# Hybrid decoder layer on eight cores: full-array value products in sliding-window group A, banks emptied by halves, and loads, copies and k's transposes at other places

## The chip, the cores and the metric

One Trainium2 chip, eight cores, one launch. Every core works on its own 2048 prompt tokens (a quarter of one of the two prompts of 8192) and on 16 of the 128 sample sequences; nothing is exchanged. The metric is device microseconds of the slowest core.

## The reference

One layer of a decoder: one wide projection, two attention mixers with a gate each, two branch projections with merge gates, an output projection and a LayerNorm.

```python
h = x @ w_in + b_in            # q, k, v, z of mixer A; q_g, k_g, v_g (g = 0..2) and z of mixer B; g_a, g_b
q, k = rope(q), rope(k)        # first 16 of 64 dimensions of a head
# A: 16 query heads, 2 kv heads, window 128, a learned sink in the softmax denominator
o_a = softmax_with_sink(q k^T / 8) v
# B: groups B0, B1, B2 with (window, dilation) (128,1), (512,4), (2048,16), 8 query heads, 4 kv heads
o_b = sum_g softmax_g(log denominator_g) * o_g
m = sigmoid(g_a) * ((o_a * silu(z_a)) @ w_br_a) + sigmoid(g_b) * ((o_b * silu(z_b)) @ w_br_b)
y = LayerNorm(alpha * x + m @ w_out) * ln_g + ln_b
```

The sample sequences (8 new tokens each) attend to caches of 128, 128, 512 and 2048 rows, and the caches shifted by 8 rows are outputs too (`sst_*`), as are the last rows of the prompt's k and v (`pst_*`).

## The kernel before

**Stages.** The attention stage runs the groups B2, B1, B0, A one after the other, each over tiles of 128 tokens: 17 full tiles (16 of the prompt, one of the sample tokens) and the halo tiles before the core's chunk, which give k and v alone. Then the gate stage computes m for 16 chunks `c` of 128 output columns and 5 groups `n` of 3 or 4 tiles (`gate_seq`), and the output stage multiplies with `w_out` and normalises.

**The order of the attention stage** is written out by `make_plan`. Its clock is the *piece*: half of a 512-column projection over 16 k-slices, or what is about as long, some 434 pieces. Each other step is put at a piece index `i` with a priority (`put(i, prio, op=...)`; within a piece the lower priority comes first). All engines walk through the same list of steps, and each does its own part in that order, so a step that waits holds whatever stands behind it in the list on that engine. The steps that matter here:
- `P`, `Z`, `Z2`: projection pieces on TensorE (L594, L607, L616), into two banks `p_acc` in turn. VectorE empties q, k, v pieces with the bias (L968). z pieces go through three ScalarE operations (exp, ln, exp, L815 to L820) and one of VectorE (L988), `un["z"]` being those that a unit needs.
- `R`: GpSimd's rotary step on k (four small operations L1267 to L1271, cast L1241), the copy of v (L1244), the rotary step on q and its cast (L1251). At the tile's last `P` piece, priority 5.
- `X`: the load of the x tile four tiles on, into the buffer of tile n-4, when TensorE has read its last piece. Issued by GpSimd (by SyncE for full tiles of A, from a copy `xs` in bf16). At the last piece of tile n-4, priority 6, so in B2 and B1 behind that tile's `R`.
- `T`: transposes on TensorE into the bank `p_tr`: k first (`j0` None), then q; VectorE copies k's into `kT` (L994), ScalarE q's (L858).
- `QK`, `PV`: scores into `p_st`, exponential on ScalarE (L876), mask on VectorE (L1002), and three pieces later the product with v. In B the value product uses 128 columns of weights, `[v | ones]` or `[ones | v]`, so that 64 output partitions hold the products and the other 64 the sums (L696). In A it is four matmuls with 64 columns of weights, v and ones, for both halves of the output partitions (L691), so that `p_ot` holds products only and `p_den` sums only.
- `FIN`, `FINL`, `FINY`: the unit's end. In A VectorE adds the sink to the sums (`dsum`, L1091) and copies the products (`nsum`, L1092), which releases both banks (`fin_dve`); ScalarE turns the sums into reciprocals (`FINL`, L894, L900); VectorE multiplies by them (L1108) and by z (L1122). A tile of A has two units (`hf` 0 and 1) of two blocks each, 32 units and two of the sample tile. The first `PV` of the next unit waits for `fin_dve`.
- `W`: weight loads by GpSimd, four quarters each. `CL`: cache blocks for the sample tokens (GpSimd), used by `CQ` and `CP`. `CS`, `BIAS`: small tables by SyncE.

**Background copies.** The shifted caches are 80 large copies of 1 MB and 32 small ones, DRAM to DRAM, issued by ScalarE (`bg_copy`): in A at every fourth piece a large one and in between a small one, from piece a0+50 on, 20 of each; then in the gate stage one in front of each step of chunks 1 to 14 as long as there are any.

**The gate stage.** Chunk c's weights `wch` (44 slices of 128 columns) are loaded by GpSimd into one of two buffers when chunk c-2 is done, one chunk ahead. Per step TensorE computes two gates (16 matmuls each, L747, L752) and two branches (8 and 4, L763, L768), columns 512 or 384; ScalarE does the sigmoids, VectorE the products, GpSimd the sum, SyncE stores it.

## Time and profile before

| | |
|---|---|
| three timed runs | 1973.32, 1975.02, 1978.56 us; median 1975.02 |
| profiled execution | 1978.69 us |
| spans of its cores, 0 to 7 | 1960.8, 1970.1, 1976.7, 1955.7, 1973.1, 1963.8, 1972.1, 1965.8 us |
| granted TensorE clock, mean | 0.982 to 0.988 |
| TensorE busy, slowest core (2) | 1865.9 us, 94% |
| VectorE, ScalarE, GpSimd busy | 43%, 28%, 28% |
| attention stage | from 0 to some 1064 us on core 2 |
| gate stage | 1064 to 1731 us |
| output stage | 1731 us to the end |

All views are of one profiled execution, of its slowest core where no other is named. Busy time of an engine counts its instructions from start to end; matmuls overlap, so the time between two starts says more than the length of one. In lists of waits the name behind the arrow is what came last before the waiting instruction.

### The profile page before, as it was taken

Reading aid. Unit: us, or ns where it says so; the run is one execution under the profiler, and the core shown is the slowest. Engines: PE = TensorE matmul, PEld = TensorE weight load, DVE = VectorE, ACT = ScalarE, POOL = GpSimd, SP = SyncE. Lnnn points to the kernel's source line nnn. Section 1 sums busy time; section 2 is a strip of 40 time slices with the busy share of each in tenths; the row PEclk is TensorE's granted clock in tenths of the full one; section 3 lists DMA queues with packets and bytes.
Section 4 is the critical chain, followed back from the end, with each engine's and each line's share of the span. In section 5 each row is a group of like instructions: output and inputs, shape, how many; then the busy total and the mean of one; then the engine's idle time right before and its main releaser. Section 6 shows DMA issues by size and latency. Waiting matters only on the chain.

```text
span 1976.7 us, 33843 instructions; the slowest of 8 cores (1955.7 to 1976.7 us)
## 1 busy us (share of the span) xinstructions
PE 1865.9 (94%) x11613; PEld 994.2 (50%) x11754; DVE 845.2 (43%) x1412; ACT 551.0 (28%) x832; POOL 553.3 (28%) x1175
## 2 busy tenths in 40 slices
PE   5899999999999899999999999998989999999997
PEld 1344444446656565555554555554445554544443
DVE  1354555555556546666564111111111111149877
ACT  0243432223544455555564111111111111100000
POOL 3465564554444433232320111111111111100000
PEclk9999999999999999999999999999989999999999
DMA  9879799879886842777825899999989963586732
GB/s 159 137 124 161 133 178 168 137 146 186 172 159 128 173 84 66 164 164 171 175 98 185 168 155 172 170 173 185 168 151 171 171 131 80 102 264 223 244 107 85
DMA packets 78149, 305.89 MB, mean 155 GB/s; under 512 B 17696, under 2 KB 37664, under 8 KB 67232
## 3 DMA queue, kind: packets, MB, share of 16 engines
q0 software_dynamic: 30384, 124.57, 40.8%
q10 hardware_dynamic: 3584, 89.27, 22.0%
q1 hardware_dynamic: 44016, 89.89, 13.9%
q8 instruction: 99, 1.62, 0.4%
q14 instruction: 66, 0.54, 0.1%
HBM read 383.82 MB, written 131.60 MB: 261 GB/s over the span
## 4 chain that ended last, share of the span: by engine, by line
PE 75%; DMA 15%; ACT 3%; issue 3%; DVE 2%; POOL 1%; ACTq 0%; DVEq 0%; POOLq 0%; SPq 0%
PE p_acc L594 25%; PE p_o L787 12%; PE p_ga L747 9%; PE p_gb L752 9%; DMA wch<-wch 6%; PE p_acc L616 6%; PE p_ma L763 4%; DMA xT<-xt 3%; DMA m_s<-mo 3%; PE p_mb L768 2%; DMA cbk<-ck_b 2%; PE p_st L677 1%; PE p_tr L663 1%; ACT biasKV L815 1%; PE p_ot L696 1%
## 5 line engine op out<-in xcount | busy, mean ns | idle before, releaser
L594 PE MATMUL p_acc<-w,xT 128*128 128x512 bf16 (+1 forms) x2713 | 623.5, 374 | 47.8 <-DMA w<-w_b2kv 16.5
L594 PEld LDWEIGHTS p_acc<-w,xT 128*128 128x128 bf16 x2800 | 259.8, 99 | 310.3 <-issue 86.6
L1143 DVE TENSOR_TENSOR tA<-p_ma,sa 128x384 f32<-128x384 f32 (+1 forms) x80 | 48.9, 611 | 558.7 <-PE p_ma L763 558.5
L747 PE MATMUL p_ga<-xg,wch 128*128 128x384 bf16 (+1 forms) x1264 | 250.7, 352 | 21.0 <-DMA wch<-wch 21.0
L752 PE MATMUL p_gb<-xg,wch 128*128 128x384 bf16 (+1 forms) x1264 | 244.8, 347 | 0.0
L787 PE MATMUL p_o<-wo,mT 128*128 128x512 bf16 x1066 | 233.7, 379 | 2.2 <-DVE tB L1146 1.1
L876 ACT ACTIVATE PT<-p_st 128x1024 bf16<-128x1024 f32 x165 | 168.0, 1018 | 167.9 <-PE p_st L677 114.1
L1294 POOL TENSOR_TENSOR mo<-tA,tB 128x384 bf16<-128x384 f32 (+1 forms) x64 | 68.0, 1062 | 461.1 <-DVE tB L1146 356.2
L747 PEld LDWEIGHTS p_ga<-xg,wch 128*128 128x128 bf16 x1264 | 124.6, 99 | 135.1 <-issue 31.4
L616 PE MATMUL p_acc<-xT,w 128*128 128x256 bf16 x1536 | 183.5, 275 | 0.0
L752 PEld LDWEIGHTS p_gb<-xg,wch 128*128 128x128 bf16 x1264 | 123.7, 98 | 108.2
L787 PEld LDWEIGHTS p_o<-wo,mT 128*128 128x128 bf16 x1088 | 106.4, 98 | 129.4 <-issue 1.2
L1002 DVE TENSOR_TENSOR PT<-PT,maskt 128x1024 bf16<-128x1024 bf16 x165 | 120.4, 730 | 115.0 <-ACT PT L876 113.4
L616 PEld LDWEIGHTS p_acc<-xT,w 128*128 128x128 bf16 x1536 | 146.8, 99 | 26.4 <-issue 8.6
L918 ACT ACTIVATE sa<-p_ga,bfm_sb 128x384 f32<-128x384 f32 (+1 forms) x80 | 49.8, 623 | 379.9 <-PE p_ga L747 379.9
L968 DVE TENSOR_TENSOR kvf<-p_acc,biasKV 128x512 f32<-128x512 f32 (+1 forms) x90 | 57.2, 636 | 102.9 <-PE p_acc L594 80.7
L922 ACT ACTIVATE sbg<-p_gb,bfm_sb 128x384 f32<-128x384 f32 (+1 forms) x80 | 49.8, 623 | 180.7 <-PE p_gb L752 180.7
L858 ACT ACTIVATE qT<-p_tr 128x512 bf16<-128x512 f32 x85 | 51.1, 602 | 154.2 <-PE p_tr L663 154.1
L1241 POOL CAST qkb<-kvf 128x256 bf16<-128x256 f32 (+1 forms) x90 | 37.5, 417 | 201.5 <-PE p_tr L663 196.9
L968 DVE TENSOR_TENSOR qf<-p_acc,biasQ 128x512 f32<-128x512 f32 x85 | 58.5, 688 | 39.0 <-PE p_acc L594 34.4
L768 PE MATMUL p_mb<-accN,wch 128*128 128x384 bf16 (+1 forms) x316 | 70.9, 347 | 0.0
L763 PE MATMUL p_ma<-ya,wch 128*128 128x384 bf16 (+1 forms) x314 | 70.8, 347 | 0.1
(141 smaller groups left out, 1991.7 us busy)
## 6 DMA issues: line engine op xcount, KB each, us to landing
sst_b<-cache_b ACTq DMA_DIRECT2D x64, 1020.0 KB, 12.9
xT<-xt POOLq DMA_DIRECT2D x73, 512.0 KB, 9.8
wch<-wch POOLq DMA_DIRECT2D x16, 1408.0 KB, 32.3
hs<-xo SPq DMA_DIRECT2D x17, 1024.0 KB, 10.2
cbk<-ck_b POOLq DMA_DIRECT2D x16, 1024.0 KB, 14.4
y<-hs SPq DMA_DIRECT2D x16, 1024.0 KB, 5.4
sst_b<-cache_b ACTq DMA_DIRECT2D x16, 1008.0 KB, 14.8
xs<-xT SPq DMA_DIRECT2D x17, 512.0 KB, 10.7
```

What stands on the lines that cost most here:

```text
L594: mm = e.matmul(p_acc[st["bank"]][:, 0:st["w"]], lhsT=xT[n % 4][:, k, :], rhs=wslot[st["slot"]][:, k, 0:st["w"]], start=(k == 0), stop=(k ...
L616: mm = e.matmul(p_acc[st["bank"]][:, j * 256:(j + 1) * 256], lhsT=wslot[st["slot"]][:, k, cw * 128:(cw + 1) * 128], rhs=xall[:, s0:s0 + 2, ...
L747: mm = e.matmul(pg[s][0][:, 0:nn], lhsT=w[:, k, :], rhs=x[:, :, k, :], start=(k == 0), stop=(k == 15))
L752: mm = e.matmul(pg[s][1][:, 0:nn], lhsT=w[:, 16 + k, :], rhs=x[:, :, k, :], start=(k == 0), stop=(k == 15))
L763: mm = e.matmul(pg[s][2][:, 0:nn], lhsT=w[:, 32 + k, :], rhs=y, start=(k == 0), stop=(k == 7))
L768: mm = e.matmul(pg[s][3][:, 0:nn], lhsT=w[:, 40 + k, :], rhs=yb[:, k, n0:n0 + nn], start=(k == 0), stop=(k == 3))
L787: mm = e.matmul(po[b][:], lhsT=mT[n % 2][:, k, tl * 128:(tl + 1) * 128], rhs=wo[cg][:, k, :], start=(k == 0), stop=(k == 15))
L858: e.activation(out=qT[:, st["j0"] // 4, t["fi"] % 2], in_=p_tr[:].rearrange("p (a b) -> p a b", a=4), func=AF.Copy).then_inc(tr_free, 1)
L876: e.activation(out=PT[st["u"] % 2][:], in_=p_st[:], func=AF.Exp, scale=SCALE).then_inc(exped, 1)
L968: e.tensor_tensor(out=dst, in0=p_acc[st["bank"]][:, 0:st["w"]], in1=bias, op=ALU.add).then_inc(acc_free[st["bank"]], 1)
L1002: e.tensor_tensor(out=pt, in0=pt, in1=m, op=ALU.mult).then_inc(masked, 1)
L1294: e.tensor_tensor(out=mo[r % 3][:, 0:nn] if n else mT[0][:, c, :], in0=tA[s][:, 0:nn], in1=tB[s][:, 0:nn], op=ALU.add).then_inc(m_rdy, 1)
```

## The change

- The value product of A takes B's form: two matmuls of 512 columns per block with `[v | ones]` and `[ones | v]`. `p_ot` then holds products below and sums above, `p_den` the reverse.
- VectorE empties the two banks by halves of the partitions: two additions of the sink to the sums, put into the half of `dsum` where the products lie, then two products of the values with z straight from the banks; `fin_dve` is given after the fourth, `r_den` (for ScalarE) after the second. `FINY` is then one multiplication by the reciprocal. The sample tile of A is emptied by four operations instead of two. The host swaps the rows of `sinkl`.
- k's transpose of a full tile stands one piece earlier.
- `X` has priority 4.8, ahead of `R`.
- The weight loads of B1, B0 and A (all but akv, za0, za1) start at other pieces.
- Background copies in A from piece a0+10 on: 30 large and 30 small ones; in the gate stage in front of groups n = 0 to 2 of even and 0 to 3 of odd chunks 1 to 13, and three in chunk 15.
- The second part of the table `cs` waits for the sixth x tile instead of the third quarter of b2q.

```diff
-            st = put(i, 4, op="T", t=t, j0=j0, use=count["tr"])
+            at_i = i - 1 if j0 is None and t["full"] else i
+            st = put(at_i, 4, op="T", t=t, j0=j0, use=count["tr"])
...
-            put(tiles[t["n"] - 4]["x_last"]["i"], 6, op="X", t=t)
+            put(tiles[t["n"] - 4]["x_last"]["i"], 4.8, op="X", t=t)
...
-    wl = [("b1kv", 2, G["B1"], 8, None), ("b1q", 3, G["B1"], 40, None),
-          ("b0kv", 0, G["B0"], G["B2"]["p_end"] + 1, G["B2"]["tiles"][-1]["p"][-1]),
-          ("b0q", 1, G["B0"], G["B2"]["p_end"] + 12, G["B2"]["tiles"][-1]["p"][-1]),
-          ("zb", 5, G["B0"], G["B2"]["p_end"] + 30, None),
+    wl = [("b1kv", 2, G["B1"], 16, None), ("b1q", 3, G["B1"], 30, None),
+          ("b0kv", 0, G["B0"], G["B2"]["p_end"] + 22, G["B2"]["tiles"][-1]["p"][-1]),
+          ("b0q", 1, G["B0"], G["B2"]["p_end"] + 36, G["B2"]["tiles"][-1]["p"][-1]),
+          ("zb", 5, G["B0"], G["B2"]["p_end"] + 50, None),
...
-          ("aq0", 2, G["A"], G["B1"]["p_end"] + 6, G["B1"]["tiles"][-1]["p"][-1]),
-          ("aq1", 3, G["A"], G["B1"]["p_end"] + 36, G["B1"]["tiles"][-1]["p"][-1]),
+          ("aq0", 2, G["A"], G["B1"]["p_end"] + 30, G["B1"]["tiles"][-1]["p"][-1]),
+          ("aq1", 3, G["A"], G["B1"]["p_end"] + 56, G["B1"]["tiles"][-1]["p"][-1]),
...
-                    if g["isA"]:
-                        for e2 in range(2):
-                            for ptile, lhs in ((p_ot, vt[:, kv, 0, 2 * e2, :]), (p_den, ones[:, 0:64])):
-                                mm = e.matmul(ptile[64 * e2:64 * e2 + 64, :], lhsT=lhs, rhs=pt[:, e2 * 512:e2 * 512 + 512],
-                                              start=(st["b"] == 0), stop=True, skip_group_check=True)
...
+                    w = 512 if g["isA"] else 256
+                    for h in range(2 if g["isA"] else 4):
+                        cp, e2 = divmod(h, 2)
+                        mm = e.matmul((p_ot, p_den)[e2][:, cp * w:cp * w + w], lhsT=vt[:, kv, cp, e2:e2 + 2, :],
+                                      rhs=pt[:, e2 * 512 + cp * w:e2 * 512 + cp * w + w],
+                                      start=(st["b"] == 0 and cp == 0), stop=True, skip_group_check=True)
...
-                    if a0 + 50 <= piece < a1 - 24:
+                    if a0 + 10 <= piece < a1 - 24:
...
-                if 1 <= c < 15 and big:
+                if (1 <= c < 14 and n < 3 + c % 2 or c == 15 and n < 3) and big:
...
-                e.tensor_tensor(out=ds3, in0=d3, in1=sink, op=ALU.add).then_inc(r_den, 1)
-                e.tensor_copy(out=nsum[:], in_=p_ot[:]).then_inc(fin_dve, 1)
+                zz = zTA[:, t["zi"], 4 * hf:4 * hf + 4, :]
+                e.tensor_tensor(out=ds3[lo], in0=o3[hi], in1=sink[hi], op=ALU.add)
+                e.tensor_tensor(out=ds3[hi], in0=d3[lo], in1=sink[lo], op=ALU.add).then_inc(r_den, 1)
+                for z in un["z"]:
+                    e.wait_ge(acc_free[z["bank"]], z["use"] + 1)
+                e.tensor_tensor(out=n3[lo], in0=o3[lo], in1=zz[lo], op=ALU.mult)
+                e.tensor_tensor(out=n3[hi], in0=d3[hi], in1=zz[hi], op=ALU.mult).then_inc(fin_dve, 1)
...
-                e.tensor_tensor(out=nsum[:], in0=nsum[:], in1=dsum[:], op=ALU.mult).then_inc(r_num, 1)
...
+                dst = ytile[t["fi"] % 2][:] if hf == 1 else ya0[:, :, cols]
+                ds3 = dsum[:].rearrange("p (a b) -> p a b", a=4)
+                e.tensor_tensor(out=dst, in0=n3, in1=ds3, op=ALU.mult).then_inc(y_done, 1)
+                return
...
-            e.wait_ge(w_in[1][2], 16)
+            e.wait_ge(x_in[1], 32)
```

## Rows read from the trace of the kernel before

**Rows 1.** The page, part 1: busy time, share of the span, instructions.
```profile
PE 1865.9 (94%) x11613; PEld 994.2 (50%) x11754; DVE 845.2 (43%) x1412; ACT 551.0 (28%) x832; POOL 553.3 (28%) x1175
```

**Rows 2.** The list of cores: span and mean granted TensorE clock.
```profile
core 2: 1976.7 us, clock 0.983
...
core 4: 1973.1 us, clock 0.982
```

**Rows 3.** Waits of TensorE, core 2, whole span: us in total, times, longest.
```profile
PE p_ga L747 <- DMA wch<-wch: 21.0, 5, 7.9
...
PE p_acc L594 <- DMA xT<-xt: 14.2, 4, 5.7
PE p_cu L713 <- DMA cbk<-ck_b: 8.0, 3, 3.7
PE p_tr L663 <- DVE kT L994: 7.7, 7, 2.1
```

**Rows 4.** By line: first and last start, gate (L747) and output (L787) matmuls.
```profile
L747 PE MATMUL p_ga<-xg,wch x1264: 326/326/634, 1064.2 to 1724.8; 128*128 128x384 bf16 x110, 128*128 128x512 bf16 x71
...
L787 PE MATMUL p_o<-wo,mT x1066: 377/379/379, 1730.8 to 1965.1; 128*128 128x512 bf16 x178
```

**Rows 5.** Timeline, TensorE, gate stage: start, length, engine, line, operation, count [idle before].
```profile
1439.29 6.44 PE L747 MATMUL p_ga<-xg,wch 128*128 128x512 bf16 x16 [7.88 <-DMA wch<-wch]
...
1465.91 3.62 PE L747 MATMUL p_ga<-xg,wch 128*128 128x512 bf16 x16
1469.36 3.62 PE L752 MATMUL p_gb<-xg,wch 128*128 128x512 bf16 x16
```

**Rows 6.** Windows: busy us (instructions) of each engine, granted clock, DMA share, GB/s.
```profile
700.00:1064.00 364.00, 345.38 (x2590) 203.25 (x2604) 212.61 (x454) 200.87 (x334) 100.56 (x207) 1.00 0.59 139
1100.00:1140.00 40.00, 39.89 (x218) 21.32 (x219) 6.11 (x10) 6.17 (x10) 6.01 (x6) 1.00 0.88 178
...
1620.00:1660.00 40.00, 37.46 (x188) 18.69 (x188) 6.12 (x10) 5.07 (x8) 6.01 (x6) 0.96 0.28 60
```

**Rows 7.** The page, parts 3 and 6: the copies' queue, and the wch loads.
```profile
q10 hardware_dynamic: 3584, 89.27, 22.0%
...
wch<-wch POOLq DMA_DIRECT2D x16, 1408.0 KB, 32.3
```

**Rows 8.** Timeline of TensorE around one value block of group A.
```profile
747.21 1.89 PE L594 MATMUL p_acc<-w,xT 128*128 128x512 bf16 x8
749.03 0.41 PE L691 MATMUL p_ot<-PT,vt 128*64 128x512 bf16 x2
...
749.59 1.90 PE L594 MATMUL p_acc<-w,xT 128*128 128x512 bf16 x8
```

**Rows 9.** The same view around one value block of B0.
```profile
607.68 0.27 PE L696 MATMUL p_ot<-PT,vt 128*128 128x256 bf16 x1
...
608.12 0.28 PE L663 MATMUL p_tr<-maskt,qkb 128*128 128x128 bf16 x2
```

**Rows 10.** Timeline of VectorE: a unit of group A; B1 sample emptied by halves.
```profile
742.94 0.68 DVE L1092 COPY nsum<-p_ot 128x512 f32<-128x512 f32 x1
...
286.00 0.68 DVE L1073 TENSOR_TENSOR sampNB<-p_ot,sampNB 64x512 f32<-64x512 f32 x1 [1.83 <-PE p_den L696]
286.70 0.69 DVE L1074 TENSOR_TENSOR sampDB<-p_ot,sampDB 64x512 f32<-64x512 f32 x1
```

**Rows 11.** Timeline of TensorE in group A: two starts after a wait or release.
```profile
744.39 0.41 PE L691 MATMUL p_ot<-PT,vt 128*64 128x512 bf16 x2
...
828.89 1.67 PE L594 MATMUL p_acc<-w,xT 128*128 128x512 bf16 x7 [0.70 <-ACT qT L858]
```

**Rows 12.** Timelines in B2: two rows of GpSimd, one of TensorE.
```profile
139.81 0.60 POOL L1199 DMA_DIRECT2D xT<-xt  x1
...
144.82 0.40 POOL L1241 CAST qkb<-kvf 128x256 bf16<-128x256 f32 x1 [2.14 <-PE p_tr L663]
...
156.94 2.35 PE L594 MATMUL p_acc<-w,xT 128*128 128x512 bf16 x8 [3.56 <-DMA xT<-xt]
```

More of the change, by code:

```diff
@@ L166, in make_plan @@
         for j0 in [None] + (list(range(0, g["nqc"], 4)) if t["full"] else []):
-            st = put(i, 4, op="T", t=t, j0=j0, use=count["tr"])
+            at_i = i - 1 if j0 is None and t["full"] else i
+            st = put(at_i, 4, op="T", t=t, j0=j0, use=count["tr"])
             count["tr"] += 1
             t["tr"].append(st)
-            t["tr_at"].append(i)
+            t["tr_at"].append(at_i)
             i += gap
@@ L512, in build_program @@
                     n_fs += 1
-                    un["fs"] = n_fs
+                    un["fs"] = un["num"] = n_fs
                     un["y_before"] = y_last
@@ L687, in pe_attention @@
                     pt, kv = PT[st["u"] % 2], st["kt"]["kv"]
-                    if g["isA"]:
-                        for e2 in range(2):
-                            for ptile, lhs in ((p_ot, vt[:, kv, 0, 2 * e2, :]), (p_den, ones[:, 0:64])):
-                                mm = e.matmul(ptile[64 * e2:64 * e2 + 64, :], lhsT=lhs, rhs=pt[:, e2 * 512:e2 * 512 + 512],
-                                              start=(st["b"] == 0), stop=True, skip_group_check=True)
-                    else:
-                        for h in range(4):
-                            cp, e2 = divmod(h, 2)
-                            mm = e.matmul((p_ot, p_den)[e2][:, cp * 256:cp * 256 + 256], lhsT=vt[:, kv, cp, e2:e2 + 2, :],
-                                          rhs=pt[:, e2 * 512 + cp * 256:e2 * 512 + cp * 256 + 256],
-                                          start=(st["b"] == 0 and cp == 0), stop=True, skip_group_check=True)
+                    w = 512 if g["isA"] else 256
[4 more added lines that the diff above has]
+                                      start=(st["b"] == 0 and cp == 0), stop=True, skip_group_check=True)
                     mm.then_inc(pv_done, 1)
@@ L1061, in dve_finish @@
                         e.wait_ge(sink_exp, 1)
-                    e.tensor_copy(out=sampNA[:, 4 * hf:4 * hf + 4, :], in_=o3)
-                    e.tensor_tensor(out=sampDA[:, 4 * hf:4 * hf + 4, :], in0=d3, in1=sink, op=ALU.add).then_inc(fin_dve, 1)
+                    N, D = (v[:, 4 * hf:4 * hf + 4, :] for v in (sampNA, sampDA))
+                    e.tensor_copy(out=N[lo], in_=o3[lo])
+                    e.tensor_tensor(out=D[lo], in0=o3[hi], in1=sink[hi], op=ALU.add)
+                    e.tensor_copy(out=N[hi], in_=d3[hi])
+                    e.tensor_tensor(out=D[hi], in0=d3[lo], in1=sink[lo], op=ALU.add).then_inc(fin_dve, 1)
                 elif g["name"] == "B2":
@@ L1107, in dve_gate @@
             if g["isA"]:
-                e.tensor_tensor(out=nsum[:], in0=nsum[:], in1=dsum[:], op=ALU.mult).then_inc(r_num, 1)
-            else:
-                e.tensor_tensor(out=nsum[0:64, :], in0=nsum[0:64, :], in1=recB[0:64, :], op=ALU.mult)
-                e.tensor_tensor(out=nsum[64:128, :], in0=dsum[64:128, :], in1=recB[64:128, :], op=ALU.mult).then_inc(r_num, 1)
-            e.wait_ge(r_num, un["fs"])
+                if hf == 1 and un["ys"] > 1:
+                    e.wait_ge(y_stored[t["fi"] % 2], 16 * (un["ys"] - 1))
+                dst = ytile[t["fi"] % 2][:] if hf == 1 else ya0[:, :, cols]
+                ds3 = dsum[:].rearrange("p (a b) -> p a b", a=4)
+                e.tensor_tensor(out=dst, in0=n3, in1=ds3, op=ALU.mult).then_inc(y_done, 1)
+                return
+            e.tensor_tensor(out=nsum[0:64, :], in0=nsum[0:64, :], in1=recB[0:64, :], op=ALU.mult)
+            e.tensor_tensor(out=nsum[64:128, :], in0=dsum[64:128, :], in1=recB[64:128, :], op=ALU.mult).then_inc(r_num, 1)
+            e.wait_ge(r_num, un["num"])
             for z in un["z"]:
                 e.wait_ge(acc_free[z["bank"]], z["use"] + 1)
-            zz = (zTA if g["isA"] else zTB)[:, t["zi"], 4 * hf:4 * hf + 4, :]
-            if g["isA"] and hf == 1:
-                if un["ys"] > 1:
-                    e.wait_ge(y_stored[t["fi"] % 2], 16 * (un["ys"] - 1))
-                dst = ytile[t["fi"] % 2][:]
-            else:
-                dst = ya0[:, :, cols] if g["isA"] else yb[:, :, cols]
-            e.tensor_tensor(out=dst, in0=n3, in1=zz, op=ALU.mult).then_inc(y_done, 1)
+            e.tensor_tensor(out=yb[:, :, cols], in0=n3, in1=zTB[:, t["zi"], 0:4, :], op=ALU.mult).then_inc(y_done, 1)
         units_of = {g["name"]: [un["no"] for un in units if un["t"]["g"] is g] for g in GROUPS}
@@ L1574 @@
     for g in range(8):
-        sinkl[:, g] = sk[e_ * 8 + g]
+        sinkl[:, g] = sk[(1 - e_) * 8 + g]
     common = {"bfm": bfm, "sinkl": sinkl,
```

## The prediction

> **What bounds the kernel now.** I read the page first: TensorE is busy for 94% of the span [rows 1]. So the time is TensorE's instruction stream plus its holes, and an edit counts only if it shortens the stream on TensorE or closes a hole. The second view is the list of cores: the metric is the slowest core, core 2 at 1976.7 us with core 4 at 1973.1 [rows 2]. The profiled execution took 1978.69 us, 2.0 more than core 2's span, and the median of the three timed runs is 1975.02, 3.7 below that execution; I sum on 1978.7 and take 3.7 off at the end. The third view is who TensorE waits for on core 2 [rows 3]: 21.0 us for weight chunks wch in the gate stage, 14.2 for x tiles, 8.0 for cache blocks, 7.7 for VectorE's copy of k's transpose.
>
> The gate stage holds the largest hole. It runs from 1064.2 to the first output matmul at 1730.8 [rows 4], 666.6 us. Undisturbed, sixteen matmuls of 512 columns take 1469.36 - 1465.91 = 3.45 us [rows 5]. One chunk c has 44 matmuls per token group over 17 tiles (4.25 x 512 columns): 44/16 x 3.45 x 4.25 = 40.3 us; sixteen chunks less the first group done before (9.5) are 635.5. The excess is 31.1 us: 22 of waiting, 9 of slow clock. After a wait of 7.88 us the next sixteen take 6.44 us instead of 3.6, half speed, 1.2 instead of 2.4 GHz [rows 5]; a hole costs its length and about a third to a half again.
>
> **The change, part by part.** (1) Background copies. Today one copy of 1 MB goes out in every gate step of chunks 1 to 12, five per 40 us; the DMA share is 0.88 in the first such chunk and 0.28 where no copy is left [rows 6], and a wch load issued 40 us ahead needs 32.3 us in the median to land [rows 7]. The change sends 30 instead of 20 large copies in group A (from piece a0+10) and 3 or 4 per chunk, 50 left for the gate stage. The queue of the copies uses 22.0% of the span for 89.27 MB, so 4.9 us of all engines per MB [rows 7]. A chunk's own traffic is 0.28 x 40 = 11 us; with five copies 36 (the waits push it past 40 with the queue behind), with four 31, with three 26. I take the wch holes as gone but for 2 us: -29 on core 2. Bounds: 0 (something else holds wch up) to -31. In group A the DMA engines are busy 0.59 of the time [rows 6], so ten more copies (49 us of engine time in 364) are covered there; if that cover fails, they delay x tiles, a hole or two of the size met under (5).
>
> (2) Value products in group A. A block is now four 512-column matmuls into half the columns each. They do not run one after the other: from the first's start, 749.03, to the next instruction, 749.59, pass 0.56 us [rows 8], though four times 3.45/16 is 0.86 [rows 5]. So halving the number does not save 0.43. In B0, where the full array is used, the same amount of output takes 608.12 - 607.68 = 0.44 us [rows 9], and the eight matmuls before A's block take 1.82 instead of 8 x 0.2156 = 1.73 us [rows 8]. The saving is 0.12 + 0.09 = 0.21, for 66 blocks 14 us.
> The Trainium skill, TensorEngine Tiling, Overview, has tiles of half the width that work independently, up to twice as fast; alone, that speaks against this edit, which would then save nothing. Its section Tiling Modes adds that a change of mode drains the engine, and that is the size left above; the trace bears out both.
>
> (3) Emptying the banks. Before: two VectorE operations of 0.68 us before the banks are released, two after. Now four on half the partitions, then one. Half the partitions do not halve the time: 0.68 and 0.69 us, started 0.70 apart [rows 10]. So the banks are released 1.5 us later (2.8 instead of 1.3), ScalarE's logarithm starts 0.7 later, the last part is one operation and a gap shorter, and VectorE works 0.6 us more per unit. VectorE is busy for 212.61 of 364 us in the stage [rows 6], so its sum is not the limit; what is queued behind the emptying (bank evacuations for the projection, masks) has 2 us and more. The next unit's first value product waits for the release. Today's gap is 0.77 us for the first of the 31 such pairs (743.62 to 744.39, [rows 10, 11]); for 25 it is 2.0 or more, for six under 1.5. (I went through the ends of L1092 and the starts of L691 for all 32 units.) These six come to lie late by 3.7 us in sum. The later logarithm also pushes ScalarE's z work and exponentials, whose chain ends last once or twice per pair of tiles, as the 0.70 us at 828.89 [rows 11]. These chains start at TensorE, so what TensorE gains inside them it waits out: per pair 0.7 + 2 x 0.21, in seven pairs 8 us, less 2 for holes that it refills. Net of (2) and (3): -14 + 3.7 + 6 = -4; bounds -14 (all hidden) and +6.
>
> (4) k's transpose one piece earlier. The kT waits are seven, 7.7 us [rows 3]: k's cast lies on VectorE behind an emptying of four operations. One piece (1.7 us) earlier it goes ahead of it. -6, bounds 0 and -9 with the clock.
>
> (5) x tiles ahead of the rotary step (4.8 before 5) on GpSimd. Today the load at 139.81 is issued after the whole rotary step, and TensorE stands 3.56 us for it until 156.94 [rows 12]. The buffer is free when TensorE has read the old tile, one piece and two attention blocks, some 3.6 us, before. Of the 14.2 us in four waits [rows 3] the head has the longest, 5.7; the other 8.5 with their slow clock are 12; together with the weight loads moved out of the way I take -8. The other side: k's rotary step, which waited for nothing, now waits for the end of the tile's last piece. Then come the issue (0.6), four small operations and a cast (2 us); the transposes want it two pieces and an attention block, 4 us, later. Covered by about 1.5 us, as GpSimd today even waits 2.14 us for TensorE before that cast [rows 12].
>
> (6) Weight loads later: they leave the stretches in which x tiles and B1's caches come late. Of the cache holes (8.0 us, [rows 3]) the longest, 3.7, hangs on a buffer freed late and stays; the others with their clock are 6, I take -4. All are issued 22 pieces and more ahead of use, a piece being 1064.2/434 = 2.45 us, so 50 us and more. (7) The table cs later and the first x loads 3 us earlier in a head where the DMA engines are full: -1.
>
> Sum on core 2: 1978.7 - 29 - 4 - 6 - 8 - 4 - 1 = 1926.7. Core 4 starts 3.6 lower; the x and cache holes differ from core to core and core 2 has the most to lose, so the slowest may then be another: I add 1, to 1927.7. Less 3.7: **1924 us**, 2.6% less.
>
> **The rivals.** A: the wch holes are not the copies' doing, or only half. Then 29 becomes 10: 1943. For it: even with five copies the median load lands in 32.3 us, within the 40 [rows 7]. Against: the DMA share, 0.88 with copies and 0.28 without [rows 6]. B: emptying on the path. If VectorE's 1.5 us hits not six but most pairs, TensorE loses (1.5 + 0.2) per unit less the slack: with the 2.0 to 2.8 us there now it needs a queue of 1 us ahead of it, 20 units x 1 = 20 us: 1944. C, the slower side: GpSimd. If k's rotary step comes late in B2 and B1, each of their 34 full tiles stalls TensorE. The cover is 1.5 us; it decides from the point where the lateness passes 1.5 us plus 54/34 = 1.6 with the clock. At 2 us late beyond the cover and 1 of clock it costs 100: 1924 + 100 = 2024. Against: the 2.14 us of idle time in [rows 12]. D: everything at the good bound: -31, -14, -9, -12, -6, -2 on core 2: 1901. E: the change does not do what it says, as the copies only move the congestion to group A: the gate gain 29 is paid back by ten x holes of 3 us: 1950 to 1975.
>
> **How the numbers follow.** Forecast 0.66, A 0.10, B 0.08, D 0.10, E 0.04, C 0.02. The forecast's own range is 1912 to 1938. The range 1905 to 1948 takes in A and B and half of D. A change of less than 0.3% (6 us) cannot be told from none. Faster by more: all but C and half of E, 0.96; same 0.02; slower 0.02.
>
> **What would show it.** Right: no wch among the waits, wch landing in 20 us or less, gate stage about 638 us; L691's place taken by two 512-column matmuls, 0.44 to the next instruction; kT gone from the waits; x waits halved; new short waits of TensorE for VectorE's emptying in group A, under 6 us. Wrong: wch waits of 10 us and more (A), group A not shorter than today (B), waits of the transposes for GpSimd in B2 (C).

## The result, and the profile after

The changed kernel takes 1965.96 us in the median of 13 runs (1959.91 to 1971.46), the kernel before 1975.02 in as many runs beside it: ratio 0.9949, 95% interval 0.9927 to 0.9971. It is faster by 0.5%, not by the 2.6% forecast, and 1966 lies outside the range 1905 to 1948. The profiled execution took 1959.91 us, the fastest of the 13. Some executions of every kernel here show a lower granted clock on half of the cores and take longer; all medians and ratios, here and below, are of the others.

The page, part 1; against [rows 1] TensorE has 4.5 us less to do, VectorE 27 more.
```profile
PE 1861.4 (95%) x11622; PEld 1003.8 (51%) x11622; DVE 872.0 (45%) x1448; ACT 551.3 (28%) x832; POOL 548.7 (28%) x1175
```

The list of cores holds what the page hides, against [rows 2]:
```profile
core 0: 1936.2 us, clock 0.989
core 1: 1958.1 us, clock 0.985
core 2: 1950.1 us, clock 0.987
core 3: 1933.1 us, clock 0.989
core 4: 1956.7 us, clock 0.985
core 5: 1933.6 us, clock 0.991
core 6: 1954.6 us, clock 0.986
core 7: 1932.1 us, clock 0.991
```
Of each two neighbouring cores (0 and 1, 2 and 3, and so on) one is done at 1932 to 1936 us and the other 17 to 23 later; this holds in all 13 runs, with 14 to 36 us between the two, and which of them it is changes. Four cores have nearly what was forecast. The metric takes one of the others.

So I cut each core's span at the same marks (the first copy of k's transpose in a group, the first gate matmul, the first output matmul) and give mean, least and most of the eight cores, in us. Column A is thus group A up to the gate stage; what lies ahead of the first mark, the head, is 34.4 us before and 34.3 after.

```
                      B2                 B1                 B0                 A                  gate               output
before                233.6 231-238      176.9 176-180      239.2 237-242      372.3 372-374      664.7 656-669      246.1
after                 228.7 226-235      172.2 172-172      235.9 234-239      379.5 371-390      647.6 646-650      246.1
after, cores 1 2 4 6  231.1              172.2              236.2              387.4              646.9              246.1
```
In the mean the gate stage gives 17.1, the B groups 12.9, and group A takes 7.2 back; on one core of each pair it takes 15.

TensorE's waits on core 1, the slowest, whole span (us in total, times, longest), against [rows 3]:
```profile
PE p_cu L709 <- DMA cbk<-ck_b: 8.3, 3, 4.3
PE p_acc L608 <- DMA w<-w_za: 7.8, 1, 7.8
PE p_ot L692 <- DVE nsum L1096: 6.4, 5, 1.9
PE p_ga L743 <- DMA wch<-wch: 5.7, 1, 5.7
...
PE p_tr L664 <- DVE kT L990: 5.1, 4, 4.5
PE p_acc L595 <- DMA xT<-xt: 4.6, 2, 2.7
```
The waits for wch went from five to one, those for x tiles from four to two. New are w_za (the weights of mixer A's z) and nsum (the release of the value banks, 0.4 us before).

**The start of group A.** Timelines of core 1: TensorE, and the five large copies that ScalarE's queue issues meanwhile (first and last):
```profile
708.17 2.29 PE L608 MATMUL p_acc<-xT,w 128*128 128x128 bf16 x20 [7.84 <-DMA w<-w_za]
```
```profile
679.64 0.64 ACTq L546 DMA_DIRECT2D sst_b<-cache_b  x1
...
701.28 0.52 ACTq L546 DMA_DIRECT2D sst_b<-cache_b  x1
```
Windows of core 1 before (first fence) and after; the DMA share is the last figure but one:
```profile
660.00:710.00 50.00, 45.77 (x393) 30.16 (x391) 23.66 (x49) 20.53 (x33) 21.81 (x51) 1.00 0.82 158
710.00:760.00 50.00, 47.73 (x403) 29.11 (x402) 28.92 (x65) 28.79 (x51) 16.01 (x30) 1.00 0.26 56
```
```profile
660.00:710.00 50.00, 40.22 (x338) 25.73 (x337) 22.48 (x48) 17.73 (x30) 21.56 (x49) 0.93 1.02 183
710.00:760.00 50.00, 46.87 (x349) 30.35 (x347) 29.86 (x62) 25.93 (x44) 10.26 (x21) 0.93 0.75 172
```
The loads of za, issued by GpSimd from 656 on, share full DMA engines with the copies. TensorE stands 7.8 us until 708.2; the granted clock is at half, 1.2 GHz, from 703.4 to 717.1; at 805.6 a cache block is 4.3 us late. Which load is late differs among the four slow cores: core 6 waits 7.8 us for za too, cores 2 and 4 only 1.8 and 0.4 us. There it is cache blocks that come late (5.5 us in two waits at 703 and 705 on core 2, 5.4 us at 711 on core 4, and some 4.6 us on both near 800). Their waits for cache blocks, core 2 and core 4, whole span:
```profile
PE p_cu L709 <- DMA cbk<-ck_b: 15.3, 6, 4.7
...
PE p_cu L709 <- DMA cbk<-ck_b: 14.0, 4, 5.4
```

**The end of B2.** Timelines of VectorE and TensorE on core 4; then the tile's view of biasQ, core 4 and core 5:
```profile
261.12 0.69 DVE L964 TENSOR_TENSOR kvf<-p_acc,biasKV 128x512 f32<-128x512 f32 x1 [8.87 <-DMA biasQ<-bias_b]
...
264.41 0.59 PE L664 MATMUL p_tr<-maskt,qkb 128*128 128x128 bf16 x4 [5.26 <-DVE kT L990]
```
```profile
DMA to landing us min/median/max: 19.7/19.7/19.7
...
DMA to landing us min/median/max: 9.2/9.2/9.2
```
Group B1's biases are issued on SyncE's queue from 240.5 on. On core 5 they land in 9 us, on core 4 in 20, when VectorE has wanted them for nearly 9 and k's cast stands behind it. In this execution core 1 (18.8 us) is late in the same way and core 6 (15.1 us) by less; on cores 2 and 3 they land in 11.2 and 9.9 us and B2 takes 226 us.

**The gate stage.** Windows of core 2 (first) and a timeline of core 1, against [rows 5, 6]; then the page's queue and loads, against [rows 7]:
```profile
1100.00:1140.00 40.00, 40.00 (x219) 21.28 (x218) 6.11 (x10) 6.24 (x10) 5.58 (x7) 1.00 0.62 160
1140.00:1180.00 40.00, 40.00 (x219) 21.24 (x217) 5.89 (x10) 6.24 (x10) 5.95 (x6) 1.00 0.44 113
```
```profile
1637.06 6.08 PE L743 MATMUL p_ga<-xg,wch 128*128 128x512 bf16 x16 [5.73 <-DMA wch<-wch]
1642.97 3.62 PE L748 MATMUL p_gb<-xg,wch 128*128 128x512 bf16 x16
```
```profile
q10 hardware_dynamic: 3584, 89.27, 15.3%
...
wch<-wch POOLq DMA_DIRECT2D x16, 1408.0 KB, 14.5
```
A load of weights lands in 14.5 us instead of 32.3. The one wait left is chunk 15's: its load goes out at 1623.74 in the first step of chunk 14, and TensorE wants it at 1631.3, 7.6 us later.

**Group A's inside.** One unit on core 5, TensorE and VectorE, against [rows 8, 10]:
```profile
892.51 0.38 PE L692 MATMUL p_ot<-PT,vt 128*128 128x512 bf16 x1 [0.44 <-DVE nsum L1096]
892.73 0.38 PE L692 MATMUL p_den<-PT,vt 128*128 128x512 bf16 x1
892.94 1.89 PE L595 MATMUL p_acc<-w,xT 128*128 128x512 bf16 x8
```
```profile
889.45 0.69 DVE L1091 TENSOR_TENSOR dsum<-p_ot,sinkexp 64x512 f32<-64x512 f32 x1
890.16 0.68 DVE L1092 TENSOR_TENSOR dsum<-p_den,sinkexp 64x512 f32<-64x512 f32 x1
890.87 0.68 DVE L1095 TENSOR_TENSOR nsum<-p_ot,zTA 64x512 f32<-64x512 f32 x1
891.57 0.69 DVE L1096 TENSOR_TENSOR nsum<-p_den,zTA 64x512 f32<-64x512 f32 x1
```
The block takes 0.43 us to the next instruction, the emptying 2.8, both as forecast.

### The profile page after: what moved, and what is told of

It is laid out like the page before. It is cut to its first block, busy times and chain, and to the rows that moved or that the text cites. A ratio compares the mean times of both kernels' runs of the same rounds, so it can differ in the third digit from the quotient of the medians.

```text
span 1958.1 us, 33724 instructions; the slowest of 8 cores (1932.1 to 1958.1 us)
## 1 busy us (share of the span) xinstructions
PE 1861.4 (95%) x11622; PEld 1003.8 (51%) x11622; DVE 872.0 (45%) x1448; ACT 551.3 (28%) x832; POOL 548.7 (28%) x1175
## 3 DMA queue, kind: packets, MB, share of 16 engines
q10 hardware_dynamic: 3584, 89.27, 15.3%
## 4 chain that ended last, share of the span: by engine, by line
PE 83%; DMA 7%; ACT 3%; DVE 3%; issue 2%; POOL 1%; ACTq 0%; DVEq 0%; SPq 0%; POOLq 0%
PE p_acc L595 25%; PE p_o L783 12%; PE p_ga L743 12%; PE p_gb L748 12%; PE p_ma L759 6%; PE p_acc L617 6%; DMA cbk<-ck_b 3%; PE p_mb L764 3%; PE p_st L678 2%; PE p_ot L692 1%; PE p_den L692 1%; PE p_tr L664 1%; DMA xT<-xt 1%; ACT biasKV L811 1%; DMA w<-w_b2kv 1%
## 5 line engine op out<-in xcount | busy, mean ns | idle before, releaser
L595 PE MATMUL p_acc<-w,xT 128*128 128x512 bf16 (+1 forms) x2800 | 632.1, 373 | 33.8 <-DMA w<-w_b2kv 17.8
L1200 POOL DMA_DIRECT2D xT<-xt x73 | 40.9, 561 | 156.8 <-PE p_acc L595 141.9
L692 PE MATMUL p_ot<-PT,vt 128*128 128x256 bf16 (+1 forms) x264 | 73.9, 300 | 6.4 <-DVE nsum L1096 6.4
## 6 DMA issues: line engine op xcount, KB each, us to landing
wch<-wch POOLq DMA_DIRECT2D x16, 1408.0 KB, 14.5
cbk<-ck_b POOLq DMA_DIRECT2D x16, 1024.0 KB, 10.8
```

The costliest lines, as they stand in the source:

```text
L595: mm = e.matmul(p_acc[st["bank"]][:, 0:st["w"]], lhsT=xT[n % 4][:, k, :], rhs=wslot[st["slot"]][:, k, 0:st["w"]], start=(k == 0), stop=(k ...
L692: mm = e.matmul((p_ot, p_den)[e2][:, cp * w:cp * w + w], lhsT=vt[:, kv, cp, e2:e2 + 2, :], rhs=pt[:, e2 * 512 + cp * w:e2 * 512 + cp * w + w],
```

## The experiments

All lengths are cut at the marks above. Where nothing else is said, theory 1 is this: the changed kernel's parts work as forecast, but on one core of each pair full DMA engines make other loads late, and that core sets the time. `a0` is the first piece of group A, `a1` its end.

```
                          B2            B1           B0           A             gate          output   median, ratio to before (95%)
copies later              230.4 225-239 172.3        235.1        390.9 383-401 647.0         246.1    1974.43  1.0014 (0.9992-1.0036)
copies alone              232.9 231-235 176.6        237.9        380.0 372-389 648.3         246.1    1973.63  1.0011 (0.9994-1.0029)
no copies edit            231.7 226-241 172.4        235.6        371.4 371-374 659.8 649-668 246.1    1965.85  0.9966 (0.9948-0.9984)
value alone               233.3 231-236 176.2        238.2        361.5 361-362 659.4         246.1    1962.21  0.9947 (0.9930-0.9965)
bias early                227.1 226-228 172.2        236.1        380.8 371-393 647.7         246.1    1956.50, 1965.92 (two runs)
copies to output          227.1 225-229 172.2        236.5        371.4 370-372 644.3         294.1    1989.64  1.0082 (1.0059-1.0104)
weights alone             233.3 229-236 174.8        235.1        372.2         661.9         246.1    1969.4 (one run)
x alone                   232.7 228-240 174.6        237.5        372.1         659.1         246.1    1965.16 (one run)
copies spread             227.2 225-229 172.2        236.6        371.4 371-373 647.3         246.1    1942.05  0.9840 (0.9809-0.9871)
order of chunks           227.1 226-228 172.2        236.3        371.8 371-373 638.8 639-639 246.1    1931.43  0.9783 (0.9746-0.9820)
value and emptying        232.3 230-236 176.3        238.1        377.4 377-380 660.6         246.3    1973.99 (one run)
kT alone                  231.1 228-233 177.7        238.3        370.6 369-372 660.3         246.2    1970.22 (one run)
products of before        227.4 226-229 172.2        235.8        370.5 370-371 638.7         246.2    1930.11  0.9795 (0.9755-0.9835)
kT late                   230.2 228-233 174.9        236.0        376.3 375-380 638.8         246.4    1940.07 (one run)
thin from first           227.0 225-229 172.2        236.5        371.5 371-374 638.8         246.2    1932.76 (one run)
```

**1. The copies alone, and all but the copies.** On the kernel before:
```diff
-                    if a0 + 50 <= piece < a1 - 24:
+                    if a0 + 10 <= piece < a1 - 24:
...
-                if 1 <= c < 15 and big:
+                if (1 <= c < 14 and n < 3 + c % 2 or c == 15 and n < 3) and big:
```


> The kernel before, with only the two edits to the copies (start at a0+10, 3 or 4 per chunk in the gate stage). Theory 1: the stretch of group A's tiles 3 to 8 goes from 136.7 us on all cores to 150 to 155 on about four, the gate stage from 656 to 669 us to 646 to 650; together the time falls by 0 to 6 us, to 1969 to 1975. Theory 2: the stretch stays at 136.7 us on all cores, and the time falls by 17 to 20 us, to 1955 to 1958.

The same two edits taken out of the changed kernel:

> The changed kernel with the copies as before (from a0+50, five per chunk of the gate stage): all the rest of the change. Theory 1: no wait for w_za, tiles 3 to 8 of group A 136.8 us on all cores, the gate stage back at 656 to 669 us with its waits for wch; the time is 2 to 8 us under the kernel before (what the shorter B groups give), 1967 to 1973. Theory 2: the waits for w_za stay, and the time is 5 to 12 us above the kernel before.

Theory 1 holds. With the copies alone, group A's tiles 3 to 8 take 151.4 to 154.1 us on cores 0, 2, 5 and 6 and 136.4 to 136.5 on the others; without them 137.1 or 137.2 everywhere, and no wait for w_za. What the two edits gain in the gate stage (16.4 in the mean) they lose at the start of group A on just the cores that set the time: the ratio is 1.0011.

**2. When the copies start.** On the changed kernel:
```diff
-                    if a0 + 10 <= piece < a1 - 24:
-                        if piece % 4 == 0 and big:
+                    if a0 + 26 <= piece < a1 - 24:
+                        if (piece % 4 == 0 or piece % 24 == 1) and big:
```


> The changed kernel, with the 30 large copies of group A sent from piece a0+26 instead of a0+10 (one more in every 24 pieces, so that their number stays the same) and the small ones from there too. Theory 1 (the copies take DMA time from the loads of za, which are issued with the first pieces of group A): TensorE's wait of 7.8 us for w_za on cores 1, 2, 4 and 6 goes, the stretch of group A's tiles 3 to 8 takes 136.8 us on all cores instead of 152 to 155 on four, the time falls by 13 to 20 us, to 1946 to 1953. Theory 2 (the loads of aq0 and aq1, moved 24 and 20 pieces closer to group A, do it): the wait stays on one core of each pair, the stretch stays at 152 to 155 us and the time within 4 us of 1966.

The wait for w_za went, and the kernel became slower, as neither theory has it. (The 7.8 us that the text gives to four cores are those of cores 1 and 6; see the start of group A above.) Tiles 3 to 8 take 141 to 150 us on all eight cores, with cache blocks late by 7 to 16 us in all, and a store is late too. Core 5, VectorE and a window:
```profile
983.44 0.69 DVE L1116 TENSOR_TENSOR ytile<-nsum,dsum 128x512 bf16<-128x512 f32 x1 [20.50 <-DMA ya_s<-ytile]
```
```profile
900.00:940.00 40.00, 38.81 (x279) 24.25 (x277) 27.01 (x57) 20.99 (x36) 12.14 (x26) 1.00 1.03 186
```
Thirty copies in fewer pieces keep the engines full for 120 us (the windows on both sides have 0.96 and 0.97); a store of ytile, issued at 942.63, is not done 40 us later, VectorE stands 20.5 us for its buffer and TensorE 17.2 behind it. So my theory of the start was too narrow. What decides is whether the engines are full, and then what is wanted soonest after its issue (has the shortest lead) is late: za, cache blocks, biases, this store.

**3. The biases earlier.**
```diff
-        put(GROUPS[gi]["first_piece"] - 4, 9, op="BIAS", g=GROUPS[gi], t=GROUPS[gi]["tiles"][0])
+        put(GROUPS[gi]["first_piece"] - (24 if gi == 1 else 4), 9, op="BIAS", g=GROUPS[gi], t=GROUPS[gi]["tiles"][0])
```


> The changed kernel, with the loads of group B1's biases issued 24 pieces ahead of the group instead of 4. On the late core of a pair they land 18.8 to 22.7 us after their issue, VectorE waits 8.9 to 11.8 us for them, and TensorE waits 5.5 to 8.2 us for k's transpose behind VectorE; on the early core they land in 7.6 to 10.5 us and nothing waits. Theory 1 (the late landing is what makes group B2 longer on the late core): that wait of TensorE goes, B2 takes 225 to 229 us on all cores instead of 226 to 228 on one and 234 to 240 on the other, and the median falls by 6 to 10 us, to 1956 to 1960. Theory 2 (the late core of a pair is behind in the DMA queues as a whole, and what is late is only the first thing that shows): another wait of the same size takes its place (x tiles, weights, cache blocks), and the median stays within 3 us of 1966.

B2 takes 225.9 to 227.9 us on all eight cores and nothing takes the wait's place: theory 1 for B2. Whether the median follows is not shown: its two runs took 1956.50 and 1965.92 us, one in the range of each theory. Group A still takes 370.7 to 393.0 us, and in the profiled execution, the longer one, it sets the slowest core (1963.9).

**4. Which edit makes the biases late.** The kernel before with only the weight loads moved (the list `wl` of the change), then with only the x loads ahead of the rotary step:
```diff
-            put(tiles[t["n"] - 4]["x_last"]["i"], 6, op="X", t=t)
+            put(tiles[t["n"] - 4]["x_last"]["i"], 4.8, op="X", t=t)
```


> The kernel before, with only the weight loads at their new pieces. The prediction gave this 4 us by the cache holes, together with part of the 8 for x tiles. Theory 1 (the moved weight loads take B1's queue free): B1 takes 172 to 174 us instead of 175.6 to 179.9 on all cores, B2 stays at 231 to 238. Theory 2 (they shift DMA load into the end of B2 and make the biases land late): the biases of B1 land in 18 us and more on the late cores, B2 2 to 8 us longer there.

> The kernel before, with only the x loads ahead of the rotary step on GpSimd. The prediction gave this 8 us, by shorter waits for x in B2. Theory 1 (the early loads close these waits): B2 takes 225 to 229 us instead of 231 to 238, B1 stays at 175 to 180. Theory 2 (it was the weight loads that left room for x): B2 stays within 2 us of the kernel before.

The weight loads give B1 2.1 and B0 4.1 in the mean and leave B2 alone (biases in 8.8 to 17.4 us). The x loads split the pairs: B2 takes 227.7 to 231.2 us on five cores, but 235.2, 239.1 and 240.0 on three, and on the last two the biases land in 21.0 and 20.5 us (before: 7.7 to 15.1 over all cores). Both are single runs.

**5. Room for the copies.** On the kernel of 3:
```diff
-                        if piece % 4 == 0 and big:
+                        if piece % 4 == 0 and piece >= a0 + 50 and big:
...
-                if (1 <= c < 14 and n < 3 + c % 2 or c == 15 and n < 3) and big:
+                if 1 <= c < 13 and n < 4 and big:
...
+                for c in big[:0 if i < 2 else 1 if i < 8 else 2]:
+                    bg_copy(e, big.pop(0))
```


> The kernel of the early biases, with the large copies laid out anew: 20 in group A from piece a0+50 as in the kernel before, 4 per chunk in chunks 1 to 12 of the gate stage (48), none beside the load of chunk 15, and the last 14 in the output stage, where the DMA share is 0.2 in its second half. Theory 1 (copies cost time only where the DMA engines are full): tiles 3 to 8 of group A take 137 us on all cores, the gate stage 638 to 644 us (no half clock after a wait for chunk 15), the output stage stays at 246: no core over 1940, median 1930 to 1942, 33 to 45 us under the kernel before. Theory 2 (every MB has its price wherever it goes): output stage longer by 5 us or more, or cores that wait for other loads; 1945 to 1962.

Up to the output stage nearly everything came as theory 1 has it; only the wait for chunk 15's weights stayed (2.4 to 4.3 us) though no copy goes out beside them. Then, on core 1:
```profile
1808.68 43.07 PE L783 MATMUL p_o<-wo,mT 128*128 128x512 bf16 x192 [24.91 <-DMA mT<-m_s]
...
1877.36 22.97 PE L783 MATMUL p_o<-wo,mT 128*128 128x512 bf16 x92 [25.61 <-DMA mT<-m_s]
```
The loads of mT are issued one token group ahead of their use. With copies in flight beside them the latest lands after 52.0 us; in the changed kernel the latest needs 15.6. The next kernel keeps the copies away from them and thins those at group A's start:
```diff
+                    if a0 + 18 <= piece < a1 - 16:
+                        if (piece % 4 == 0 and piece >= a0 + 50 or piece % 8 == 1 and piece < a0 + 50) and big:
...
+                if (1 <= c < 13 and n < 4 or c == 15 and n < 3) and big:
...
+                for c in big[:0 if i < 12 else 2]:
```


> The kernel of the early biases with another layout of the large copies: in group A one per 8 pieces from piece a0+18 to a0+50, one per 4 from there to a1-16 (26 in all), 4 per chunk in chunks 1 to 12, none in 13 and 14, 3 in chunk 15, and the few left after the last loads of the output stage (its tiles from 12 on). The output stage with 14 copies from its tile 2 on took 284 to 301 us instead of 246, with TensorE waiting up to 25.6 us for mT; all before it was on time. Theory 1 (a copy costs nothing where the engines have room and no load is due soon): tiles 3 to 8 of group A take 137 to 140 us on all cores, the gate stage 643 to 646 us, the output stage 246 to 248: no core over 1942, median 1932 to 1944. Theory 2 (group A has no room before a0+50, however thin the copies): tiles 3 to 8 take 145 us or more on one core of each pair, median 1946 to 1960.

The median is 1942.05: as theory 1 has it, but for the gate stage, 647.3 instead of 643 to 646. The cores end at 1928.8 to 1940.2 us, and group A takes 370.6 to 373.1 on all of them.

**6. Chunk 15's lead.**
```diff
-        gate_seq = [(c, n) for c in range(14) for n in range(NG)] + [(c, n) for n in range(NG) for c in (14, 15)]
+        gate_seq = [(c, n) for c in range(14) for n in range(NG)] + [(14, 0)] + [(c, n + 15 - c) for n in range(NG - 1) for c in (14, 15)] + [(15, NG - 1)]
```
(and the loads of wo one step later)

> The same, and the last two chunks of the gate stage interleaved one token group later, so that the weights of chunk 15 are issued two steps (16.7 us) ahead of their use instead of one (9.5 us). If the remaining hole of the gate stage is that load's short lead, the wait of 4 to 6 us and the half clock after it go, and the gate stage takes 636 to 638 us, 7 to 9 us less than in the kernel without this edit. If the load lands late whatever its lead (the copies' doing), the gain is under 3 us.

The gate stage takes 638.6 to 639.1 us on all cores, 8.5 less, with no wait for wch and no half clock in it. This kernel beats both: 1931.43 us in four runs, 2.2% under the kernel before; below it is called the clean kernel. Its fastest and its slowest core:
```profile
core 6: 1922.9 us, clock 0.992
core 7: 1930.0 us, clock 0.990
```

**7. Group A's products and their emptying.** The kernel before with the full-array product but the old emptying (the second product multiplies with ones alone, so group A's output is not the attention's), then with the emptying by halves as well:
```diff
-                    if g["isA"]:
-                        for e2 in range(2):
-                            for ptile, lhs in (...):
+                    w = 512 if g["isA"] else 256
+                    for h in range(2 if g["isA"] else 4):
+                        ... lhsT=(ones[:] if g["isA"] and e2 else vt[:, kv, cp, e2:e2 + 2, :]) ...
```


> The kernel before, with only the value product of group A on the full array: two matmuls of 512 columns into 128 partitions, emptied by the two operations of before. The second one multiplies with ones in all 128 columns, so group A's output is not the attention's. The prediction had 0.21 us for each of 66 blocks, 14 us; from its first tile with attention to the first gate matmul group A took 372.1 us. If that sum stands and none of it is waited out, group A takes 358 us (1961 in all). If most of it is waited out at the chains over ScalarE and VectorE, as the net result of the change suggests (370.5 to 373), it takes 366 or more here too, and the emptying by halves costs little of its own.

> The kernel before, with the value product of group A on the full array and the emptying by halves, nothing else. With the value product alone, group A took 361.4 us from its first tile with attention to the first gate matmul, against 372.1. If the emptying by halves is what gives this back, as the changed kernel with the old copies (371.1) suggests, it takes 370 to 372.5 here too. If it was k's transposes or the x loads that cost time in group A, it takes 362 to 366 here.

TensorE's waits in group A, 700 to 1070 us: value alone, core 0; with the emptying, core 2.
```profile
PE p_st L672 <- ACT PT L871: 7.8, 8, 2.4
PE p_acc L594 <- DVE zTA L983: 5.1, 7, 1.1
PE p_tr L663 <- DVE kT L989: 4.1, 3, 2.1
```
```profile
PE p_st L672 <- ACT PT L871: 12.0, 8, 2.4
PE p_ot L691 <- DVE nsum L1095: 5.6, 6, 1.9
PE p_tr L663 <- DVE kT L989: 5.2, 4, 3.2
```
The product alone takes 10.8 us off group A, between the two theories; the emptying by halves puts 15.9 on, and 377.4 lies above both of its ranges. Of the 15.9 the waits for exponentials, for the banks (0.4 us before) and for kT show 4.2, 5.2 and 1.1. The rest, some 5 us, fits the clock: in group A it is granted at half for 3.4 us on every core with the product alone and for 13.7 to 19.7 with the emptying, and half of the 10.3 us and more in between is 5 us and more. By the same records TensorE's busy time in group A grows by 5.6 us in the mean of the cores, for the same matmuls.

**8. k's transposes, and what hides what.**
```diff
+            at_i = i - 1 if j0 is None and t["full"] else i
```


> The kernel before, with only k's transposes one piece earlier. The prediction gave 6 us by seven waits of TensorE for kT, 7.7 us in sum. If they go and nothing takes their place, B2, B1 and B0 together take 4 to 7 us less than before on undisturbed cores (B2 231 to 233, B1 174 to 175.6, B0 237 to 238), at no cost in group A. If k's rotary step on GpSimd comes too late for the earlier transposes, waits for qkb appear and the sum is the same or longer.

> The kernel with the interleaved chunks (1931.4 us), with group A's value products and its emptying as in the kernel before. Theory 1 (what the full array saves, the emptying by halves takes back): group A takes 369 to 371 us from its first tile with attention to the first gate matmul, as with k's transposes alone (370.3), against 371.5 to 373 in the kernel with both, and the median is 1929 to 1932. Theory 2 (in the whole the two edits still save some of the predicted 4 us, since other waits are gone): group A takes 374 or more, and the median is 1934 or more.

> The kernel with the interleaved chunks, with k's transposes at their old piece. On the kernel before, the value products and the emptying gave 376.9 us of group A with the transposes at the old piece. If the transposes' place is what hides part of the emptying (k's cast no longer stands behind it on VectorE), group A takes 375.5 to 378 here and 1 to 3 us more fall on the B groups, 1935 to 1940 in all. If not, group A stays at 371 to 373.

Alone the transposes give 1.7 us in group A, 2.5 in B2 and 0.9 in B0. The three B groups together gain 2.6, not the 4 to 7 expected, though the kT waits go from 7.7 us to 0.6 on seven cores. In B1 something takes their place: the wait for kT (1.7 us) is gone, but TensorE waits for an x tile on all eight cores (2.1 to 5.8 us) where the kernel before has such a wait on four (1.5 to 3.2), and B1 takes 177.7 instead of 176.9. In the clean kernel, where x tiles and weights are moved too, the old piece of the transposes costs 3.1 in B2, 2.7 in B1 and 4.5 in group A, 9.0 in the mean span (one run). And there products and emptying are worth nothing: without them group A takes 370.5 instead of 371.8 and the median is 1930.11 instead of 1931.43, the intervals of the ratios overlapping.

**9. Start or rate.** On the clean kernel; the two theories are of this run alone:
```diff
-                    if a0 + 18 <= piece < a1 - 16:
-                        if (... or piece % 8 == 1 and piece < a0 + 50) and big:
+                    if a0 + 10 <= piece < a1 - 16:
+                        if (... or (piece - a0) % 8 == 2 and piece < a0 + 50) and big:
```


> The kernel with the interleaved chunks, with the copies in group A from piece a0+10, as in the changed kernel, but large ones only every 8 pieces until a0+50. Theory 1 (the start is what hurts: the loads of za are still in flight at a0+10): TensorE waits 4 us or more for w_za on some core, tiles 3 to 8 take 145 us or more there. Theory 2 (the rate is what hurts, one large and one small copy per 4 pieces beside the group's own loads): 136.8 us on all cores, as with the start at a0+18, and no core over 1933.

Theory 2, the rate: tiles 3 to 8 take 137.0 to 137.8 us with the start of the changed kernel and half its rate of large copies, and w_za is waited for by 0.6 us at most. Core 1:
```profile
660.00:710.00 50.00, 48.26 (x426) 32.57 (x425) 25.82 (x55) 22.34 (x41) 22.62 (x51) 1.00 0.98 183
710.00:760.00 50.00, 45.61 (x345) 29.17 (x343) 32.46 (x68) 26.94 (x46) 14.05 (x28) 1.00 0.58 134
```

## Why the prediction was wrong

**(1) Copies: here it failed.** "In group A the DMA engines are busy 0.59 of the time, so ten more copies are covered there": the 0.59 is the mean from 700 us on, and the stretch in which the copies now begin lies ahead of it (679.6 us on core 1), beside the loads of za. Core 1 of the kernel before, which issues these loads from 670 to 692:
```profile
680.00:690.00 10.00, 10.00 (x67) 5.58 (x66) 6.88 (x12) 3.82 (x5) 5.08 (x13) 1.00 1.04 216
690.00:700.00 10.00, 10.00 (x60) 5.46 (x59) 4.92 (x9) 2.48 (x4) 5.29 (x11) 1.00 1.06 195
700.00:710.00 10.00, 10.00 (x109) 6.65 (x107) 2.99 (x9) 4.89 (x8) 4.60 (x11) 1.00 0.54 103
```
One large copy per four pieces is more than is left there; one per eight is not (experiment 9). The price was not "a hole or two of the size met under (5)" but 15 us on one core of each pair, four of eight, and the slowest sets the time. That the changed kernel moves its copies out of one full stretch into another was rival E, given 0.04; its size (1950 to 1975) was right, its place (x tiles) was not. The gate stage was right in kind: -29 was forecast for core 2, it got 666.6 - 646.0 = 20.6. The rest is chunk 15's load: core 2 waits 2.4 us for it in the kernel before and 5.0 in the changed one, and the wait stays when no copy goes out in chunks 13 to 15 (4.3 us on core 1 in experiment 5). With it mended the stage takes 638.8, as forecast for the mended stage (638).

**(2) and (3) Products and emptying.** Forecast -14, +3.7, +6, net -4. Measured on the kernel before: -10.8 and +15.9, net +5.1; in the clean kernel with the transposes earlier +1.3. The products came as priced: 0.43 us for a block instead of 0.44, and of 66 x 0.21 = 14 about 3 are waited out at ScalarE and zT, which is the 7 x 2 x 0.21 in the forecast's chains. The emptying was mis-sized, and with it the sign of the net: what the sum gives to it (3.7 for tight units, 7 x 0.7 for chains, less 2) is some 7 us, and it costs 15.9. Rival B had 20 us for it, by waits at the banks in most units; there are six such waits, as in the forecast, and they are 5.2 us where 3.7 was forecast. What costs more stands behind them: the later exponentials and k's transposes add 5.3, and the slower clock some 5. The prediction has a hole cost "its length and about a third to a half again", but its sum for group A has no such term.

**(4) Transposes.** Forecast -6. On the kernel before they give 4.3 over the four groups (2.5 in B2, 0.9 in B0, 1.7 in A, and B1 0.8 longer, behind x tiles); in the clean kernel 9.0, as there they also hide part of the new emptying (group A takes 376.3 without them). The kT waits go as forecast; how much that gives depends on what stands behind them.

**(5) x tiles.** Forecast -8. Waits for x on core 2 fell from 14.2 us to 6.0, so the mechanism holds. But the earlier loads make the biases late on some cores, two of eight with this edit alone and one of each pair in the changed kernel with the old copies (19.0 to 22.7 us there, 8.4 to 10.5 on the others). With the biases earlier too, B2 goes from 233.6 to 227.1, 3.1 of it by the transposes, and the x loads alone give B1 2.3: some 5.7 in place of 8. Which transfer is next in line for a full queue is what I did not ask, though I asked it of GpSimd's instructions, where nothing happened (rival C).

**(6) and (7).** Weight loads: -4 forecast, 6.2 in B1 and B0 (one run). The head: -1 forecast, 34.4 to 34.3 in the mean, nothing; the table cs was not moved by itself in any run.

**+1 for the slowest core.** I allowed 1 us for another core being slowest. The mean span fell by 23.0, the slowest core's by 18.6 and the median of the runs by 9. With the biases issued earlier, the copies thinned at group A's start and a few of them left to the end of the output stage, and the last two chunks interleaved, the kernel stands at 1931.4. That is inside the range, but it is another kernel than the one forecast. Copies, x tiles, weights and transposes remove the holes they were meant to; what was wrong is what the moved copies and loads run into, and the price of the emptying.

## What to carry to other kernels

A transfer moved into a stage is covered by the DMA share of the windows it lands in, not by the stage's mean; take windows of 10 to 40 us and list every load, store and bias in them with its lead. In an eight-core kernel read every core before the sum: a gain on four cores is none. An edit on an engine that is "only" 43% busy is priced by what stands behind it, best by running it without its counterpart, as the product without its emptying.

## What the runs showed of the hardware

Of two neighbouring cores one loses by much: in all 13 runs exactly one of each pair ends 14 to 36 us later, and the same load of B1's biases lands in 9.2 us on core 5 and in 19.7 on core 4. The Trainium skill (HBM Reference, Specifications (TRN2)) has it that the two cores of a domain share one memory's bandwidth, about 358 GB/s each with both streaming. The pairs of this case would fit that, but no run shows it: none has one core of a pair idle. In the window 660 to 710 cores 0 and 1 move 186 and 183 GB/s, and core 1 is the late one. These figures understate the memory's own traffic: over core 1's span the page has 263 GB/s read and written and 156 moved by packets, and the 89.27 MB of copies, which are both read and written, are part of the difference. Why just one core of a pair is late stays open.

The time that a transfer's packets take is no constant: the same 89.27 MB of copies used 22.0% of the engines' time before and 15.3% after. The prediction's estimate of 4.9 us per MB, from the 22.0%, is therefore nearly half as high again as what the 15.3% gives (1958.1 x 0.153 / 89.27 = 3.4).

VectorE's operations on 64 partitions cost as much as on 128 (0.68 to 0.69 us for 512 columns), in every pairing of banks and buffers used here.

Short holes cost clock as well: with the emptying by halves TensorE idles 10 us more in group A, in waits of 3.2 us at most on core 2, and the granted clock is at half for 13.7 us or more there instead of 3.4 (experiment 7).
